# Six RMS norms of a diffusion layer: squares added in pairs on VectorE before TensorE sums them

## What was changed

In `half_squares` VectorE adds the squares of two neighbouring chunks in place (`pair_add`), and TensorE multiplies that one tile by the matrix of ones (`pair_stats`), so that a norm takes four matmuls and not eight. A pending addition is put into VectorE's instructions at the first of three places that comes: ahead of product 5 of a pair, behind the gate of product 22, or directly ahead of the matmul that needs it. The six norms and their steps are set by these lines, which the change leaves as they are (`c0` to `c3`, `a` and `b` of the last list are the norms; `a` in the first four lists is a set of small matmuls for the modulation; `of(g, n, m)` stands for n steps of `g` behind product 5 and m at the pair's end):

The diff:

```diff
--- before.py
+++ after.py
@@ -256,7 +256,7 @@
     lr = v_unit = ktok = decay = scan = qk = ea_f = g_unit = conv_begin = conv_mm = conv_u = conv_taps = wout = skip
     state_mm = state_step = scores = mask = pv_state = pv_local = onorm_a = onorm_b = skip
     load_w13 = load_w2q = prod = prod2 = copy_x = copy_s5 = silu = add_v = add_x = gate = g_sum = s_sum = s2_sum = t_sum = skip
-    copy_d = evict_d = load_w2t = down_plain = skip
+    pair_add = pair_stats = copy_d = evict_d = load_w2t = down_plain = skip
     down_half = square_half = stats_half = root_half = final_half = skip
 
 
@@ -283,6 +283,14 @@
             self.wait_ge(("ones",), ("sq", nid, kc))
             ins = self.mm(c.ps[:, b, :], c.onesB[:], self.sq(nid, kc), kc == 0, kc == last)
         self.then_inc(ins, "pe_stats", ("stats", nid) if k0 + n == last + 1 else ("statg", nid, k0))
+
+    def pair_stats(self, nid, b, kc):
+
+        c = self.chip
+        if kc == 0:
+            self.bank(b, ("ln", nid))
+        self.wait_ge(("ones",), ("sqa", nid, kc))
+        self.then_inc(self.mm(c.ps[:, b, :], c.onesB[:], self.sq(nid, kc), kc == 0, kc == 6), "pe_stats", ("stats", nid) if kc == 6 else ("statg", nid, kc))
 
     def ada_mm(self, m, j, off, ready, opens, by):
 
@@ -807,6 +815,10 @@
         self.wait_ge(("rstd", nid), self.x_at[(kc, blk)], before)
         self.then_inc(self.tt(c.f32(toff, 512), c.xv(kc, blk), self.rstd(nid), ALU.mult), "dve_norm", ("tmp", nid, kc))
 
+    def pair_add(self, nid, kc):
+        self.wait_ge(("sq", nid, kc), ("sq", nid, kc + 1))
+        self.then_inc(self.tt(self.sq(nid, kc), self.sq(nid, kc), self.sq(nid, kc + 1), ALU.add), "dve_sum", ("sqa", nid, kc))
+
     def final(self, nid, blk, kc):
         c = self.chip
         self.wait_ge(("rstd", nid), self.x_at[(kc, blk)])
@@ -1223,7 +1235,7 @@
         self.bg = deque()
         self.nid = self.tmps = self.ups = self.sils = self.downs = self.ring = 0
         self.wide, self.in_ring = True, False
-        self.tmp_by = {}
+        self.tmp_by, self.adds = {}, []
         self.x_blk = {}
 
     def tick(self, n):
@@ -1444,12 +1456,19 @@
         u.sqs[nid] = (off, 2)
         for k0 in range(0, 8, 2):
             if k0:
-                u.stats(nid, b, k0 - 2, 2, 7)
+                self.flush_adds()
+                u.pair_stats(nid, b, k0 - 2)
             for kc in (k0, k0 + 1):
                 u.square(nid, blk, kc, ("statg", nid, k0 - 2) if k0 else before)
+            self.adds.append((nid, k0))
             yield True
-        u.stats(nid, b, 6, 2, 7)
+        self.flush_adds()
+        u.pair_stats(nid, b, 6)
         yield True
+
+    def flush_adds(self):
+        while self.adds:
+            self.u.pair_add(*self.adds.pop())
 
     def one_root(self, nid, b, off):
         self.u.rs[nid] = off
```

## What the kernel has to compute

```python
def rmsnorm(x, g):
    xf = x.astype(jnp.float32)
    y = xf * lax.rsqrt(jnp.mean(xf * xf, axis=-1, keepdims=True) + EPS)
    return (y * g.astype(jnp.float32)).astype(x.dtype)

def swiglu(h, w1, w3, w2):
    return (jax.nn.silu(h @ w1) * (h @ w3)) @ w2

# in block():
h = rmsnorm(x, norm_ffn1) * (1.0 + m(1)) + m(0)
x = x + 0.5 * m(2) * swiglu(h, w1_ffn1, w3_ffn1, w2_ffn1)
h = rmsnorm(x, norm_mix) * (1.0 + m(4)) + m(3)
...
h = rmsnorm(x, norm_ffn2) * (1.0 + m(7)) + m(6)
x = x + 0.5 * m(8) * swiglu(h, w1_ffn2, w3_ffn2, w2_ffn2)
```

## Where the time went without the edit

| | |
|---|---|
| time, median of 3 runs | 1185.36 us (1185.3 to 1185.93) |
| the profiled execution: its own time | 1187.61 us |
| its span, slowest core (core 7) | 1186.0 us (cores 1180.4 to 1186.0) |
| mean granted TensorE clock, share of full | 0.986 on core 7 (0.986 to 0.995) |
| TensorE (PE) busy | 1125.2 us, 95% |
| VectorE (DVE) busy | 853.9 us, 72% |
| ScalarE (ACT) busy | 574.8 us, 48% |
| the chain that ended last | PE 80%, DVE 7%, DMA 5% |

### Profiler output for the unedited kernel

How to read it: one execution, slowest core, us unless ns; L and a number is a source line. 1 busy time by engine, 2 the same in 40 slices (tenths; PEclk the granted TensorE clock), 3 DMA queues, 4 the chain that set the end, 5 groups by cost and what they waited for, 6 DMA issues and landing times.

```text
span 1186.0 us, 20110 instructions; the slowest of 8 cores (1180.4 to 1186.0 us)
## 1 busy us (share of the span) xinstructions
PE 1125.2 (95%) x6200; PEld 525.7 (44%) x6200; DVE 853.9 (72%) x1433; ACT 574.8 (48%) x986; POOL 166.4 (14%) x278
## 2 busy tenths in 40 slices
PE   3699999999999998999999999999999999999996
PEld 0244444444444443444454444444444444444445
DVE  3377777797676779685488867577787987788636
ACT  5244145645434447686656445443244545524423
POOL 3012000001101000141345322000000000001100
PEclk9699999999999999999999999999999999999999
DMA  9999998338996982010512373084184328437804
GB/s 222 163 136 165 197 166 172 72 91 186 167 165 101 162 178 50 15 27 18 101 28 60 94 141 73 2 145 86 36 137 86 63 41 141 86 90 146 156 1 143
DMA packets 39415, 127.82 MB, mean 108 GB/s; under 512 B 3984, under 2 KB 10640, under 8 KB 31248
## 3 DMA queue, kind: packets, MB, share of 16 engines
q0 software_dynamic: 26496, 100.90, 50.9%
q1 hardware_dynamic: 12816, 25.63, 6.5%
HBM read 208.54 MB, written 14.68 MB: 188 GB/s over the span
## 4 chain that ended last, share of the span: by engine, by line
PE 80%; DVE 7%; DMA 5%; issue 4%; ACT 2%; POOL 1%; DVEq 0%; ACTq 0%; POOLq 0%
PE ps L271 79%; DMA sb_arena<-w_ada 5%; DVE sb_arena L771 4%; DVE sb_arena L768 3%; ACT sb_arena L584 1%; ACT ps L584 1%; POOL sb_arena L1055 1%; PE ps L463 0%; DVEq L230 0%; ACT L584 0%; POOL sb_arena L1147 0%; ACTq L230 0%; DVE sb_modT L771 0%; DVE sb_der L768 0%; DVEq L2011 0%
## 5 line engine op out<-in xcount | busy, mean ns | idle before, releaser
L271 PE MATMUL ps<-sb_arena 128*128 128x512 bf16 (+3 forms) x5392 | 1077.5, 362 | 29.5 <-DVE sb_arena L768 9.5
L271 PEld LDWEIGHTS ps<-sb_arena 128*128 128x128 bf16 (+1 forms) x5392 | 488.6, 98 | 596.5 <-issue 69.5
L771 DVE TENSOR_TENSOR sb_arena<-sb_arena 128x1024 bf16<-128x1024 bf16 (+5 forms) x582 | 327.6, 592 | 57.6 <-ACT sb_arena L584 37.0
L584 ACT ACTIVATE sb_arena<-ps 128x512 f32<-128x512 f32 (+1 forms) x383 | 220.5, 598 | 171.9 <-PE ps L271 165.6
L584 ACT ACTIVATE ps<-ps 128x512 f32<-128x512 f32 x228 | 131.9, 580 | 252.7 <-PE ps L271 205.7
L768 DVE SCALAR_TENSOR_TENSOR sb_arena<-ps,sb_der,sb_arena 128x512 f32<-128x512 f32 (+1 forms) x192 | 138.5, 725 | 56.2 <-PE ps L271 44.9
L771 DVE TENSOR_TENSOR ps<-ps,sb_arena 128x512 f32<-128x512 f32 x172 | 119.9, 699 | 79.4 <-ACT ps L584 44.9
L771 DVE TENSOR_TENSOR sb_arena<-sb_arena,ps 128x512 bf16<-128x512 f32 (+1 forms) x192 | 131.1, 683 | 50.1 <-PE ps L271 42.4
L584 ACT ACTIVATE sb_arena<-sb_arena 128x512 bf16<-128x512 f32 (+4 forms) x193 | 120.9, 658 | 76.8 <-DVE sb_arena L768 55.2
L1055 POOL DMA_DIRECT2D sb_arena<-w_ffn x56 | 30.2, 545 | 550.9 <-PE ps L271 550.5
L584 ACT ACTIVATE sb_arena<-sb_arena,sb_modT,sb_der 128x512 bf16<-128x512 f32 x64 | 51.6, 812 | 58.6 <-DVE sb_arena L771 32.9
(11 more groups left out here) (48 smaller groups left out, 220.1 us busy)
## 6 DMA issues: line engine op xcount, KB each, us to landing
sb_arena<-w_ffn POOLq DMA_DIRECT2D x44, 1024.0 KB, 11.8
sb_arena<-w_ada POOLq DMA_DIRECT2D x36, 512.0 KB, 21.5
sb_arena<-w2q_ffn POOLq DMA_DIRECT2D x16, 640.0 KB, 16.1
sb_arena<-w2q_ffn POOLq DMA_DIRECT2D x12, 768.0 KB, 14.3
sb_arena<-xspill SPq DMA_DIRECT2D x6, 1024.0 KB, 11.3
y<-sb_arena SPq DMA_DIRECT2D x24, 256.0 KB, 3.8
sb_arena<-x POOLq DMA_DIRECT2D x4, 1024.0 KB, 12.6
sb_arena<-x SPq DMA_DIRECT2D x4, 1024.0 KB, 15.1
```

The costliest lines, as they stand in the source:

```text
L271: return self.h.matmul(out, lhsT, rhs, start=start, stop=stop, skip_group_check=onto)
L584: return self.h.activation(out=out, in_=in_, func=func, **kw)
L771: return self.h.tensor_tensor(out=out, in0=in0, in1=in1, op=op)
```

## A guess before measuring

TensorE, back to back in the up phases, sets the end; waits for additions in VectorE's queue outweigh saved matmuls: 14 + 3 - 1 + 6 - 5 = +17 us, less some for slack, gives 1199 us, 8 in 10 between 1190 and 1205.

## Measured

The kernel now needs 1.8% more time.

The kernel takes 1208.06 us (median of 5, 1207.23 to 1208.85), the kernel before on the same chip 1185.79 us: ratio 1.0182, 95% interval 1.0172 to 1.0193, so 22 us slower. The slowest core's span went from 1186.0 to 1206.1 us. A few executions of the kernels further down, and of the kernel before beside them, fell in a slower state with a lower clock on one die; ratios leave them out, medians do not.

A forecast was written before the change was run, and what follows sets the result against it.

The forecast's parts named there:

- Matmuls taken away: Up phases of the fast matrix product: 24 matmuls leave back-to-back TensorE, 0.216 us each, saving 5.2 us.
- Ten waits in mid-pair: Additions queued behind a pair's last VectorE sums: ten TensorE waits, 14 us; product-22 additions, plus 3; panel columns, minus 1.
- Two last blocks: Blocks directly after their squares: about 3 us for the one traced, as much for the norm ending in the down phase.
- Taken off for slack: An unitemized deduction from the +17 us sum, for waits that overlap slack already there.
- the strongest way to the other side: VectorE's last sums run ahead when TensorE is late; waits vanish after a phase's first: 1181 us; faster has chance 0.06.
- The load of the additions as such: Rival in the experiments: VectorE's added load itself costs the time; 1196 us if only twelve additions stay; no chance given.

## Review

### Why the prediction was right in direction and too small

The main cause of the 22 us: the additions are put behind other work in VectorE's in-order queue, so that TensorE, which had been back to back, waits for them twelve times (22.7 us of idle time on core 0, where 0.87 us had stood before in the same places), and behind the two longest waits it also runs at half its clock. With all 24 additions kept and only moved ahead of the pair's last sums on VectorE, the kernel took 1.0018 times the kernel before and not 1.0182.

Each of the six norms has four additions, 24 in all. Ten add squares made at a pair's end and are wanted in the middle of the next pair; two stand directly behind the squares of a norm's last step, with TensorE waiting (called the two last blocks here); twelve add squares made in mid-pair and have room. The forecast was a sum of such terms, +17 us, lowered to 13.6 us.

- **Matmuls taken away (24 x 0.216 = 5.2 us): right.** In the kernel that added only the twelve blocks with room, the stretches of the six norms became 2.6 us shorter for twelve matmuls.
- **Ten waits in mid-pair (forecast 14 + 3 - 1 = 16 us): right.** With the two last blocks summed without an addition, ten new waits of 14.4 us in all were left. A gap costs 0.16 us more than its idle time, since the record of the last matmul ahead of it is 0.38 us long and the next would have started after 0.216; that makes 16.0 us. The sum fits in part by luck: where the pair before also adds behind its product 22 the wait was 1.62 us and not 1.50, 0.12 us more and not up to 0.42, and the 0.16 us per gap, which the forecast left out, made up for it.
- **Two last blocks (forecast 6 us): too small.** TensorE idles 3.24 and 5.07 us there. Before, the first did not wait and the second waited 0.87 us; with 0.16 us more for the first gap that is 7.6 us. For the second the forecast took 294.4 us as the time when TensorE goes on in the trace before, but the first of that block's two matmuls stood at 293.61 us.
- **Missed: the clock.** The forecast had no term for it. On core 0 the granted clock fell from 1.00 to 0.50 in both long waits: the 32 matmuls behind the first long wait took 2.6 us longer than at full clock and the 48 behind the second 1.7 us: 4.3 us. Some of that took the place of a wait of 1.05 us on an eviction, which stood 4 us behind the first of these blocks before and is gone on this core. Cores where the clock came back sooner lost less: against 40 matmuls at full clock (9.61 us behind the first wait, that eviction's wait included, as on core 4, and 40 x 0.216 = 8.64 us behind the second), the eight cores lost some 2.0 to 3.7 us, core 0 the most. With the two last blocks alone summed without an addition the clock stayed at 1.00 on all eight cores, and the kernel took 1.0106 times the kernel before.
- **Taken off for slack (17 brought down to 13.6 us): wrong.** Beside that eviction's wait the traces show nothing that absorbs the gaps. TensorE's other waits hardly moved (on evictions 9.5 and 9.0 us in all, on the slowest cores), and two grew on all cores, one in the mixer from 0.30 to 0.69 us and one behind the last of these norms from 0.43 to 0.98 us. VectorE's last sums, which the forecast named as the strongest way to the other side, did not run ahead after a late start: they stand behind the gate of the same pair, which needs TensorE's last product. Successive waits were 1.50 and then 1.62 us each.

The sum by what was measured, on core 0: 16.0 + 7.6 + 4.3 - 5.2 - 1.05 = 21.7 us, and 22.6 us with the two waits that grew, against 22.3 us. The stretch of core 0 itself agrees: from the first sum of these norms to the end of the program it took 1006.97 us before and 1027.65 us after, 20.7 us more, and the first wait with its 1.66 us lies ahead of that. (Whole spans of one core do not compare: the first sum came at 173.5 us on core 0 before and, less that wait, at 176.8 us after, and in one profile the eight cores differ by up to 4 us there.)

The step that failed is thus the size of the sum, and not its mechanism: it had no term for the clock (4.3 us on core 0, 3.25 us less the eviction's wait), it took the two last blocks for 6 us where they measured 7.6 us, and it took off 3.4 us for a slack that the traces do not show.

The load of the additions as such is at most a small part of it: with half of them kept, in places with room, the kernel took 1183.73 us beside 1184.31 us (ratio 0.9999, 0.9990 to 1.0009). Of the 2.6 us that twelve matmuls fewer are worth there, 1.6 us were given back in four longer waits of TensorE. One of them, by 0.55 us, is again an addition ahead of an eviction in VectorE's queue; the cause of the other three stays open.

The Trainium skill bears on two of these points. Its page "PSUM — Partial Sum Buffer", section "Engine vs sequencer instructions", says that the queues of ScalarE, VectorE and GpSimdE are strictly first in, first out; the trace agrees, as on core 0 an addition with its squares ready at 288.61 us ran behind sums that end at about 291.9 us. Its page "TensorE: Matmul & The Clock Gate", section "What's actually happening", says that the throttled clock is the default and activity releases it; the trace agrees, as on core 0 the clock falls to 0.50 while TensorE idles for 3.24 us and is back at 1.00 some 6 us into the matmuls behind.

### What to carry to other kernels

Work moved from the engine that sets the time to one with idle share is free only if its result stands in time in that engine's queue: look up what is queued between the moment the inputs are ready and the moment the result is wanted, not the engine's busy share. Put the small operation that the critical engine waits for ahead of sums that nobody needs yet. Add to the price of a gap on TensorE what the clock takes after it: look in the windows behind existing gaps of about that length. The kernel before had such a place, a wait of 1.78 us near 690 us, behind which the clock of its slowest core fell.

### What was not expected of the hardware

- TensorE's ten waits of up to 1.6 us left the clock at 1.00 on all eight cores; the wait of 2.9 us dropped it on all eight, and the one of 3.2 us (3.5 us on two cores) on seven of eight in the changed kernel and, as one of 3.5 us, on four of eight with the ten waits taken out.
- A shorter wait can do it too, by chance as far as is known: behind the wait of 1.78 us for GpSimd near 690 us, alike in all kernels, the clock fell on one core of eight before, on two in the changed kernel, and in the four other kernels on none, three, four and six.
- On core 0 the low clock began inside both long waits, so that part of it cost nothing: 1.7 us were lost behind the wait of 5.1 us and 2.6 us behind the one of 3.2 us. On cores 1 to 3 it was the other way round: 40 matmuls took 11.4 to 11.7 us behind the longer wait and 10.0 to 10.1 us behind the shorter, so the length of a wait did not tell which cost more.
- An addition of two 128x512 bf16 tiles in place lengthened a row of VectorE's operations by 0.33 us (1.96 us for four, 1.63 us for three), less than the 0.42 us of one by itself.
